# First prompt attention: GpSimd makes a part of each head's mix

## The chip, the core and the metric

The kernel runs on one NeuronCore of a Trainium2 chip. PE (TensorE) multiplies matrices, DVE (VectorE), ACT (ScalarE) and GpSimd (POOL in the profile) work elementwise, SP (SyncE) issues transfers. Each has a queue of its own, worked off in order, and they wait for each other with semaphores. The metric is the time of one execution on the device, in microseconds; lower is better.

## What is computed

The reference runs two decoder layers over a prompt of 1040 rows (16 learned ones and 1024) and over 8 decode sequences. The change touches only the prompt's differential attention of layer 0, 8 heads, causal. Each head has two score matrices, over two halves of its 128 features, each with a softmax of its own; the output uses their difference:

```
p = jax.nn.softmax(jnp.where(mask, s + bias, -jnp.inf), axis=-1)
a = p[:, :, :, 0] - lam * p[:, :, :, 1]
o = jnp.einsum('bhgqk,bkhe->bqhge', a.astype(v.dtype), v)
```

After it each head's output row of 128 is divided by its root mean square, scaled with a gain and multiplied with a SiLU gate. Everything is float32.

## The kernel before, in words

The whole kernel is a sequence of stages: input projection, gated DeltaNet, prompt attention of layer 0 (prefix `aa` in the profile), decode attention and output projection; then layer 1 in the same manner, whose prompt attention (`ac`) comes from the same function with `diff` false and isn't changed.

`prompt_attention` cuts the first 1024 query rows into 8 tiles t = 0 to 7 of 128 rows. Tile t sees nb = t + 1 blocks of 128 keys, so W = 128 (t + 1) columns of scores. One step of work is a pair (tile, head), 64 in all, numbered n = 8 t + h. A helper, `pipeline(first, last, stages)`, writes out each engine's instructions: at step k it calls each stage for n = k - lag, in the order of the list. That list is what sets the order on each engine; no scheduler moves anything.

For a head n:

- PE, `scores` (lag 0, L1739): both halves' scores into PSUM.
- DVE, `maxima` (lag 0, L1889 and L1898): adds the bias, writes the negated scores into `prob[:, n % 2]` (two buffers) and keeps the row minimum of them.
- ACT, `exps` (lag 0, L1797): exponentials in place, with row sums `den`.
- DVE, `combine` (lag 1): the reciprocal of the sums (L1907), the ratio of the halves in one column (L1913), and the mix (L1919): one `scalar_tensor_tensor`, mix = prob1 * ratio + prob0, over all W columns.
- PE, `turn_first` and `turn_rest` (lag 2, L1753): transposes the blocks of the mix; ACT copies them out (L1806).
- PE, `values` (lag 3, L1770); ACT scales the output (L1815).

When a tile's last head (h = 7) has passed, three more stages follow: DVE's `gated` (lag 4: the square L1933, the sum over each head L1934, mean and epsilon L1936 into `rs`, times the gate L1938), GpSimd's `root` (lag 6, L1708: `rs` to the power -0.5, 128 rows by 8), and DVE's `normed` (lag 6, L1945: times that root). On DVE the order in a step is `maxima`, `combine`, `gated`, `normed`. On GpSimd `root` is the only stage. `maxima` of head n waits until the mix of head n - 2 has read its buffer of `prob`.

Of the kernel before, what the change touches and what calls it, by code (L numbers as in the profile page):

```python
# [16 lines left out]
ALU = mybir.AluOpType  # L17
# [3 lines left out]
P = 128  # L21
# [1555 lines left out]
def pipeline(first, last, stages):  # L1577

    for k in range(first, last + max(lag for _, lag in stages)):
        for stage, lag in stages:  # L1580
            if first <= k - lag < last:
                stage(k - lag)


def prompt_attention(nc, m, tok, diff, out_gain, outs):
# [9 lines left out]
    TURN = 2 if diff else 1  # L1595
    tag = "aa" if diff else "ac"
    NEAR = 2 * P
    with ExitStack() as own:
# [3 lines left out]
        prob = sb("prob", [P, 2, NC, L])  # L1602
        mix = sb("mix", [P, 2, L]) if diff else None
# [9 lines left out]
        if not diff:  # L1613
# [2 lines left out]
            equal, rank = sb("equal", [P, wmax]), sb("rank", [P, wmax])  # L1616
            neg, count, left = sb("neg", [P, 1]), sb("count", [P, len(tiles)]), sb("left", [P, len(tiles)])
        names = ("neg_set restored mark_step marked written bias_in bias_mm bias_out gate_in gain_in gain_out scores_mm near_out far_out lowest exp_half "
                 "combined turned probs_out pv_mm o_out rs_out y_ready y_mm y_turned half_set step gated recip_out "
                 "ratio_out")  # L1620
        s = {x: m.sem(f"{tag}_{x}") for x in names.split()}

# [35 lines left out]
        def turn_bank(n, k):  # L1658
            p = heads[n][0]
            return p.turns[(groups_before[n] + k) % len(p.turns)]  # L1660

        def at_tile_end(stage):
            return lambda n: stage(heads[n][0]) if heads[n][1] == H - 1 else None
# [12 lines left out]
        with nc.Block() as block:  # L1676
# [20 lines left out]
            @block.gpsimd  # L1697
            def _(pool):
                if diff:
                    nc.gpsimd.memset(minus_half[:], -0.5).then_inc(s["half_set"], 1)  # L1700
                    pool.wait_ge(s["half_set"], 1)
                    pool.wait_ge(s["gain_in"], 16)
                    nc.gpsimd.tensor_scalar(gain[:], gain[:], 1.0 - LAM_INIT, None, ALU.mult).then_inc(s["gain_out"], 1)

                def root(p):

                    pool.wait_ge(s["rs_out"], 2 * p.t + 1)
                    nc.gpsimd.tensor_tensor(rs[0:p.R], rs[0:p.R], minus_half[0:p.R], ALU.pow).then_inc(s["rs_out"], 1)  # L1708

                if diff:  # L1710
                    pipeline(0, N, [(at_tile_end(root), TURN + 4)])

            @block.tensor
            def _(pe):
                pe.wait_ge(s["bias_in"], 32)
                for k in range(4):
                    last = nc.tensor.matmul(m.ps[:, k, :].rearrange("p (h c) -> p h c", c=NEAR), flip[:],
                                            upside[:, 2 * k:2 * k + 2, :], start=True, stop=True)
                last.then_inc(s["bias_mm"], 1)
                pe.wait_ge(s["bias_out"], 1)  # L1720

                def scores(n):
                    p, h = heads[n]
                    if not diff:
                        if n >= 2:
                            pe.wait_ge(s["lowest"], n - 1)
                        for w in range(0, p.W, 512):
                            w1 = min(w + 512, p.W)
                            last = nc.tensor.matmul(region(n, 0, 0, w, w1), m.qT[:, h, p.q0:p.q0 + p.R],  # L1729
                                                    m.kT[:, h // G, w:w1], start=True, stop=True)  # L1730
                        last.then_inc(s["scores_mm"], 1)
                        return
                    for k, (w0, w1) in enumerate(chunks[n]):
                        unit = chunks_before[n] + k
                        if unit >= 2:
                            unit_read(pe, unit - 2)
                        for c in range(NC):
                            half = slice(64 * c, 64 * c + 64)
                            last = nc.tensor.matmul(region(n, c, k, w0, w1), m.qT[half, h, p.q0:p.q0 + p.R],  # L1739
                                                    m.kT[half, h // G, w0:w1], start=True, stop=True)  # L1740
                        last.then_inc(s["scores_mm"], 1)

                def turn(n, ks):
                    p, h = heads[n]
                    src = mix[:, n % 2] if diff else prob[:, n % 2, 0]
                    pe.wait_ge(s["combined"] if diff else s["exp_half"], n + 1)
                    for k in ks:
                        b0, bn = p.groups[k]
                        used = groups_before[n] + k + 1 - len(p.turns)
                        if used >= 1:  # L1750
                            pe.wait_ge(s["probs_out"], used)
                        for b in range(b0, b0 + bn):
                            last = nc.tensor.transpose(m.ps[:, turn_bank(n, k), (b - b0) * P:(b - b0 + 1) * P],  # L1753
                                                       src[:, b * P:b * P + P], m.ident[:])
                        last.then_inc(s["turned"], 1)

                def turn_first(n):
                    turn(n, range(len(heads[n][0].groups))[:2])

                def turn_rest(n):  # L1760
                    if len(heads[n][0].groups) > 2:
                        turn(n, range(len(heads[n][0].groups))[2:])

                def values(n):
                    p, h = heads[n]
                    pe.wait_ge(s["probs_out"], groups_before[n + 1])
                    if n >= 1:
                        pe.wait_ge(s["o_out"], n)
                    for b in range(p.nb):
                        last = nc.tensor.matmul(out_place(n), probT[:, n % 2, b, 0:p.R],  # L1770
                                                m.v[:, b, h // G * P:h // G * P + P], start=(b == 0),
                                                stop=(b == p.nb - 1))
                    last.then_inc(s["pv_mm"], 1)

                def turn_out(half):
                    def stage(p):
                        pe.wait_ge(s["y_ready"], p.t + 1)
                        if 2 * p.t + half >= 1:
                            pe.wait_ge(s["y_turned"], 2 * p.t + half)
                        for h in range(4):  # L1780
                            last = nc.tensor.transpose(m.ps[:, 7, h * P:h * P + p.R],
                                                       y[0:p.R, (4 * half + h) * P:(4 * half + h + 1) * P],
                                                       m.ident[0:p.R, 0:p.R])
                        last.then_inc(s["y_mm"], 1)
                    return at_tile_end(stage)

                pipeline(0, N, [(scores, 0), (turn_first, TURN), (values, TURN + 1), (turn_rest, TURN),
                                (turn_out(0), TURN + 5), (turn_out(1), TURN + 6)])
# [63 lines left out]
            def _(dve):  # L1852
# [5 lines left out]
                def maxima(n):  # L1858
# [5 lines left out]
                    bias_p = bias[0:p.R, h, at:at + p.W - near]  # L1864
                    if n >= 2 and diff:
                        dve.wait_ge(s["combined"], n - 1)
                    elif n >= 2:
                        dve.wait_ge(s["turned"], groups_before[n - 1])
                    if not diff and p.t >= 2:
# [34 lines left out]
                def combine(n):  # L1904
                    p, h = heads[n]
                    dve.wait_ge(s["exp_half"], NC * (n + 1))
                    nc.vector.reciprocal(inv[0:p.R, n % 4, :], den[0:p.R, n % 4, :]).then_inc(s["recip_out"], 1)  # L1907
                    if not diff:
                        return

                    dve.wait_ge(s["recip_out"], n + 1)
                    r = ratio[0:p.R, n % 2:n % 2 + 1]
                    nc.vector.scalar_tensor_tensor(out=r, in0=inv[0:p.R, n % 4, 1:2], scalar=m.lam[0:p.R, 0:1],  # L1913
                                                   in1=den[0:p.R, n % 4, 0:1], op0=ALU.mult, op1=ALU.mult)\
                        .then_inc(s["ratio_out"], 1)
                    dve.wait_ge(s["ratio_out"], n + 1)
                    if n >= 2:
                        dve.wait_ge(s["turned"], groups_before[n - 1])
                    nc.vector.scalar_tensor_tensor(out=mix[0:p.R, n % 2, 0:p.W], in0=prob[0:p.R, n % 2, 1, 0:p.W],  # L1919
                                                   scalar=r, in1=prob[0:p.R, n % 2, 0, 0:p.W], op0=ALU.mult,  # L1920
                                                   op1=ALU.add).then_inc(s["combined"], 1)

                def gated(p):
# [1312 lines left out]
```

## Time and profile before

| | |
|---|---|
| median of 3 runs | 2581.89 us (2571.91 to 2585.48) |
| the profiled execution, own time | 2584.1 us |
| its span | 2582.4 us |
| mean granted PE clock | 0.91 |
| busy: PE, DVE, ACT, GpSimd | 84%, 45%, 27%, 10% of the span |
| first mix begins, last mix begins | 986.1 us, 1223.3 us |

The shares over the whole span mix stages with different limits. The stage of the change takes some 250 us of the 2582, so it has to be read by itself: in stretches of time, then by groups of instructions, then at single instants. In a row of the timeline the first number is the start, the second how long it took, both in microseconds.

### The profile page before, as it was taken

How to read it: one execution, taken by the hardware profiler on the slowest of the kernel's cores; microseconds unless marked ns; L12 is line 12 of the kernel's file. 1: busy time of each engine (PE TensorE's matmuls, PEld its weight loads, DVE VectorE, ACT ScalarE, POOL GpSimd, SP SyncE). 2: the span in 40 equal slices, each digit the busy share in tenths (PEclk: the TensorE clock that was granted, in tenths of full speed). 3: DMA queues.
4: the chain of work that ended last, by engine and by line, in shares of the span. 5: the costliest groups of instructions: out<-in, count | busy, mean ns of one | idle time of the engine just before them, and what ended most of it. 6: DMA issues, size and time to landing. Idle time of an engine off the chain costs nothing. (4 is left out here: it accounts for less than half of the span.)

```text
span 2582.4 us, 30461 instructions
## 1 busy us (share of the span) xinstructions
PE 2177.9 (84%) x9786; PEld 1315.3 (51%) x9786; DVE 1161.8 (45%) x2439; ACT 685.1 (27%) x1592; POOL 247.3 (10%) x343
## 2 busy tenths in 40 slices
PE   7999999786888876888486999868999958885698
PEld 3444566453777864566253445524644336652333
DVE  1000000657665546899241111177898856630112
ACT  3221000232333334667200111052121136540011
POOL 0000000000433210000331000020000000013200
PEclk9999999898899987899676999989999979986799
DMA  7000110100000012000499101023000020018831
GB/s 252 34 33 33 36 33 16 53 19 12 5 9 5 9 43 76 17 18 9 149 300 302 64 25 57 8 65 115 16 16 24 24 77 26 17 37 263 270 122 41
DMA packets 127685, 176.30 MB, mean 68 GB/s; under 512 B 22944, under 2 KB 97376, under 8 KB 126512
## 3 DMA queue, kind: packets, MB, share of 16 engines
q1 hardware_dynamic: 94392, 127.06, 14.9%
q0 software_dynamic: 10352, 25.36, 3.0%
q10 hardware_dynamic: 22800, 22.13, 2.7%
q8 instruction: 72, 1.18, 0.2%
q14 instruction: 69, 0.57, 0.1%
HBM read 146.03 MB, written 28.56 MB: 68 GB/s over the span
## 5 line engine op out<-in xcount | busy, mean ns | idle before, releaser
L554 PE MATMUL banks<-actT 128*128 128x350 f32 (+1 forms) x960 | 284.3, 459 | 7.8 <-ACTq L564 7.8
L198 PE MATMUL banks<-fr_w,actT 128*128 128x512 f32 (+1 forms) x640 | 239.3, 532 | 0.0
L554 PEld LDWEIGHTS banks<-actT 128*128 128x128 f32 x960 | 183.2, 191 | 108.0 <-ACTq L564 8.0
L481 PE MATMUL banks<-ptg_w,heads 128*128 128x512 f32 (+1 forms) x432 | 185.8, 592 | 1.7 <-ACT heads L428 1.7
L3015 DVE TENSOR_SCALAR_CACHE_REDUCE ch_hits<-c_chosen,ch_cand 128x384 bf16<-128x384 f32 (+1 forms) x186 | 175.9, 946 | 21.2 <-DVE ch_cand L3020 15.4
L198 PEld LDWEIGHTS banks<-fr_w,actT 128*128 128x128 f32 x640 | 114.0, 193 | 126.2 <-issue 126.2
L2463 PE MATMUL banks<-a_pages,actT 128*128 128x512 f32 x384 | 166.3, 593 | 0.0
L481 PEld LDWEIGHTS banks<-ptg_w,heads 128*128 128x128 f32 (+1 forms) x432 | 77.7, 180 | 109.3 <-issue 109.3
L616 PE MATMUL banks<-actT,kv_rows 128*128 128x350 f32 (+1 forms) x384 | 116.9, 463 | 12.2 <-DMA kv_rows<-w_in_e_dram 12.2
L1797 ACT ACTIVATE aa_prob<-aa_prob,aa_mx 128x128 f32<-128x128 f32 (+7 forms) x128 | 98.1, 767 | 101.3 <-DVE aa_mx L1898 101.3
L2463 PEld LDWEIGHTS banks<-a_pages,actT 128*128 128x128 f32 x384 | 72.3, 190 | 88.9 <-issue 88.9
L302 DVE COPY fr_stage<-banks 128x512 f32<-128x512 f32 (+3 forms) x18 | 7.6, 427 | 229.3 <-PE banks L198 222.5
L2463 PE MATMUL banks<-c_pages,actT 128*128 128x512 f32 x256 | 110.1, 592 | 0.0
L616 PEld LDWEIGHTS banks<-actT,kv_rows 128*128 128x128 f32 x384 | 74.2, 193 | 53.2 <-issue 14.5
L1739 PE MATMUL banks<-heads 64*128 64x512 f32 (+3 forms) x384 | 87.0, 558 | 11.6 <-DVE aa_prob L1889 5.5
L571 DVE COPY b_qkvT<-banks 128x350 f32 (+1 forms) x18 | 9.4, 522 | 168.5 <-PE banks L554 168.5
L1770 PE MATMUL banks<-kv_rows,aa_probT 128*128 128x128 f32 x576 | 83.1, 293 | 2.4 <-ACT aa_o L1815 1.9
L1770 PE MATMUL banks<-kv_rows,ac_probT 128*128 128x128 f32 x576 | 79.1, 283 | 2.9 <-ACT ac_o L1815 2.3
L2463 PEld LDWEIGHTS banks<-c_pages,actT 128*128 128x128 f32 x256 | 48.6, 190 | 61.6 <-issue 61.6
L1770 PEld LDWEIGHTS banks<-kv_rows,aa_probT 128*128 128x128 f32 x576 | 75.2, 205 | 6.2 <-ACT aa_probT L1806 3.4
L1729 PE MATMUL banks<-heads 128*128 128x512 f32 (+3 forms) x192 | 74.6, 500 | 2.4 <-DVE ac_bias L1854 2.4
L1770 PEld LDWEIGHTS banks<-kv_rows,ac_probT 128*128 128x128 f32 x576 | 70.9, 195 | 8.9 <-ACT ac_probT L1806 4.5
(520 smaller groups left out, 3484.3 us busy)
## 6 DMA issues: line engine op xcount, KB each, us to landing
tok_rows<-fr_stage SPq DMA_DIRECT2D x8, 1028.0 KB, 3.9
fr_w<-w_in_e_dram SPq DMA_DIRECT2D x8, 1024.0 KB, 24.8
a_pages<-cache_a_k_dram SPq DMA_DIRECT2D x56, 128.0 KB, 2.9
c_pages<-cache_c_k_dram SPq DMA_DIRECT2D x54, 128.0 KB, 3.1
a_pages<-cache_a_k_dram POOLq DMA_DIRECT2D x52, 128.0 KB, 3.2
c_pages<-cache_c_k_dram POOLq DMA_DIRECT2D x49, 128.0 KB, 3.2
actT<-w_in_e_dram SPq DMA_DIRECT2D x6, 1024.0 KB, 5.3
a_pages<-cache_a_v_dram SPq DMA_DIRECT2D x48, 128.0 KB, 4.1
```

The costliest lines, as they stand in the source:

```text
L198: last = nc.tensor.matmul(m.ps[:, j, 0:g[1]], m.actT[:, c, t * P:t * P + P], weights[j][:, c, :], start=(c == 0), stop=(c == KC - 1))
L302: V.tensor_copy(stage[place(t, j), t % 2, starts[j]:starts[j] + groups[j][1]], m.ps[place(t, j), j, 0:groups[j][1]]).then_inc(s["dve_out"], 1)
L481: last = nc.tensor.matmul(m.ps[0:r, j, 0:g[1]], rows[:, slot, c, 0:r], weights[j][:, c, :], start=(c == 0), stop=(c == KC - 1))
L554: last = nc.tensor.matmul(m.ps[:, NS * j + k, 0:tn], wring[:, s, c, j * P:(j + 1) * P], m.actT[:, c, t0:t0 + tn], start=(c == 0), stop=(c ...
L571: copy(part[2][:, bass.ds(4 * i + 2 * s + j, 1), t0:t0 + tn], m.ps[:, NS * j + k, 0:tn]).then_inc(first_out if j == 0 else second_out, 1)
L616: last = nc.tensor.matmul(m.ps[:, bank, 0:tn], wring[:, n % 2, c, bank // NS * P:(bank // NS + 1) * P], m.actT[:, c, t0:t0 + tn], start=(c ...
L1729: last = nc.tensor.matmul(region(n, 0, 0, w, w1), m.qT[:, h, p.q0:p.q0 + p.R], m.kT[:, h // G, w:w1], start=True, stop=True)
L1739: last = nc.tensor.matmul(region(n, c, k, w0, w1), m.qT[half, h, p.q0:p.q0 + p.R], m.kT[half, h // G, w0:w1], start=True, stop=True)
L1770: last = nc.tensor.matmul(out_place(n), probT[:, n % 2, b, 0:p.R], m.v[:, b, h // G * P:h // G * P + P], start=(b == 0), stop=(b == p.nb - 1))
L1797: nc.scalar.activation(dst, dst, ACT.Exp, scale=-1.0, bias=mx[0:p.R, n % 2, 2, c:c + 1], accum_out=den[0:p.R, n % 4, c:c + 1]).then_inc(s[ ...
L2463: last = nc.tensor.matmul(m.ps[0:r, bank + j, :], m.actT[:, c, t * P:t * P + r], wt[:, c, j * 512:(j + 1) * 512], start=(c == 0), stop=(c ...
L3015: ins = V.tensor_scalar(hits[0:r, 0:x.shape[-1]], x[0:r], cand[0:r, j:j + 1].bitcast(F32), None, ALU.is_ge, ALU.add, accum_out=count[0:r, ...
```

## The change

From four key blocks on (tiles 3 to 7) GpSimd computes the first `shared` = 128 * (nb // 4) columns of the mix: 128 columns in tiles 3 to 6, 256 in tile 7. It takes two instructions: multiply the second half by the ratio into `mix`, then add the first half. DVE's mix covers the remaining columns. PE waits for both parts before it transposes, and `maxima` waits for both before it overwrites `prob`.

```diff
+        shared = [P * (p.nb // 4) for p, _ in heads]
+        shared_before = [sum(w > 0 for w in shared[:n]) for n in range(N + 1)]
...
+                def mixed(n):
+
+                    p, h = heads[n]
+                    if not shared[n]:
+                        return
+                    out = mix[0:p.R, n % 2, 0:shared[n]]
+                    pool.wait_ge(s["ratio_out"], n + 1)
+                    if n >= 2:
+                        pool.wait_ge(s["turned"], groups_before[n - 1])
+                    nc.gpsimd.tensor_scalar(out, prob[0:p.R, n % 2, 1, 0:shared[n]], ratio[0:p.R, n % 2:n % 2 + 1],
+                                            None, ALU.mult).then_inc(s["mix_step"], 1)
+                    pool.wait_ge(s["mix_step"], shared_before[n + 1])
+                    nc.gpsimd.tensor_tensor(out, out, prob[0:p.R, n % 2, 0, 0:shared[n]], ALU.add)\
+                        .then_inc(s["shared"], 1)
+
                 if diff:
-                    pipeline(0, N, [(at_tile_end(root), TURN + 4)])
+                    pipeline(0, N, [(mixed, 1), (at_tile_end(root), TURN + 4)])
...
                     pe.wait_ge(s["combined"] if diff else s["exp_half"], n + 1)
+                    if diff and shared[n]:
+                        pe.wait_ge(s["shared"], shared_before[n + 1])
...
                     if n >= 2 and diff:
                         dve.wait_ge(s["combined"], n - 1)
+                        if shared[n - 2]:
+                            dve.wait_ge(s["shared"], shared_before[n - 1])
...
-                    nc.vector.scalar_tensor_tensor(out=mix[0:p.R, n % 2, 0:p.W], in0=prob[0:p.R, n % 2, 1, 0:p.W],
-                                                   scalar=r, in1=prob[0:p.R, n % 2, 0, 0:p.W], op0=ALU.mult,
+                    w0 = shared[n]
+                    nc.vector.scalar_tensor_tensor(out=mix[0:p.R, n % 2, w0:p.W], in0=prob[0:p.R, n % 2, 1, w0:p.W],
+                                                   scalar=r, in1=prob[0:p.R, n % 2, 0, w0:p.W], op0=ALU.mult,
                                                    op1=ALU.add).then_inc(s["combined"], 1)
```

GpSimd's queue in this stage before the change, from the constant for the root to the end of the stage; a repeated row is counted at its end (x8):

```order
L1697 UNCONDITIONAL_BRANCH
L1700 MEMSET aa_minus_half 128x8
L1703 TENSOR_SCALAR aa_gain<-aa_gain 128x1
L1708 TENSOR_TENSOR aa_rs<-aa_rs,aa_minus_half 128x8 x8
L1676 UNCONDITIONAL_BRANCH
```

The same queue after it, up to the root of tile 2 (lines below L1661 are shifted; L1708 is now L1711):

```order
L1711 TENSOR_TENSOR aa_rs<-aa_rs,aa_minus_half 128x8 x2
L1722 TENSOR_SCALAR aa_mix<-aa_prob,aa_ratio 128x128
L1725 TENSOR_TENSOR aa_mix<-aa_mix,aa_prob 128x128
L1722 TENSOR_SCALAR aa_mix<-aa_prob,aa_ratio 128x128
L1725 TENSOR_TENSOR aa_mix<-aa_mix,aa_prob 128x128
L1722 TENSOR_SCALAR aa_mix<-aa_prob,aa_ratio 128x128
L1725 TENSOR_TENSOR aa_mix<-aa_mix,aa_prob 128x128
L1722 TENSOR_SCALAR aa_mix<-aa_prob,aa_ratio 128x128
L1725 TENSOR_TENSOR aa_mix<-aa_mix,aa_prob 128x128
L1722 TENSOR_SCALAR aa_mix<-aa_prob,aa_ratio 128x128
L1725 TENSOR_TENSOR aa_mix<-aa_mix,aa_prob 128x128
L1711 TENSOR_TENSOR aa_rs<-aa_rs,aa_minus_half 128x8
```

The roots of tiles 0 and 1 come first; that of tile 2 stands behind the five pairs of the heads 0 to 4 of tile 3, and the roots of tiles 3 to 6 stand in the same place in the next tile. The root of tile 7 is behind all pairs.

DVE's queue in tile 4, around the `normed` of tile 3, before the change:

```order
L1898 ISA aa_mx 128x1
L1907 RECIPROCAL aa_inv<-aa_den 128x2
L1913 SCALAR_TENSOR_TENSOR aa_ratio<-aa_inv,lam,aa_den 128x1
L1919 SCALAR_TENSOR_TENSOR aa_mix<-aa_prob,aa_ratio 128x640
L1945 TENSOR_TENSOR aa_y<-aa_y,aa_rs 128x1024
L1889 TENSOR_SCALAR aa_prob,aa_mx<-banks 128x128 x2
```

And after the change:

```order
L1920 ISA aa_mx 128x1
L1929 RECIPROCAL aa_inv<-aa_den 128x2
L1935 SCALAR_TENSOR_TENSOR aa_ratio<-aa_inv,lam,aa_den 128x1
L1942 SCALAR_TENSOR_TENSOR aa_mix<-aa_prob,aa_ratio 128x512
L1968 TENSOR_TENSOR aa_y<-aa_y,aa_rs 128x1024
L1911 TENSOR_SCALAR aa_prob,aa_mx<-banks 128x128 x2
```

Nothing moved on DVE; only the mix is 128 columns shorter.

## Rows read from the trace of the kernel before

**Rows 1.** Stretches: length; PE, PEld, DVE, ACT, POOL busy; PE clock; DMA share; GB/s
```profile
1056.00:1082.00 26.00, 22.07 (x128) 14.63 (x128) 22.98 (x90) 15.40 (x40) 2.54 (x1) 0.87 0.06 21
...
1186.00:1225.00 39.00, 33.67 (x235) 24.68 (x234) 37.28 (x113) 27.59 (x56) 2.54 (x1) 1.00 0.00 1
...
1060.00:1225.00 165.00, 141.91 (x946) 100.82 (x947) 155.89 (x544) 113.86 (x258) 10.91 (x5) 0.97 0.04 14
```
**Rows 2.** DVE's groups, 1060 to 1225 us: busy, mean ns, idle before
```profile
L1889 DVE TENSOR_SCALAR_CACHE_REDUCE aa_prob<-banks 128x256 f32<-128x256 f32 (+3 forms) x70 | 31.1, 482 | 5.4 <-PE banks L1739 4.7
...
L1945 DVE TENSOR_TENSOR aa_y<-aa_y,aa_rs 128x1024 f32<-128x1024 f32 x5 | 6.1, 1218 | 0.0
```
**Rows 3.** Groups by shape: the mix
```profile
L1919 DVE SCALAR_TENSOR_TENSOR aa_mix<-aa_prob,aa_ratio 128x1024 f32<-128x1024 f32 x8 | 10.3, 1284 | 0.3
...
L1919 DVE SCALAR_TENSOR_TENSOR aa_mix<-aa_prob,aa_ratio 128x384 f32<-128x384 f32 x8 | 4.9, 618 | 0.5 <-DVE aa_ratio L1913 0.2
```
**Rows 4.** Timeline of DVE in tile 5: ratio, mix and what follows
```profile
1127.65 0.22 DVE L1913 SCALAR_TENSOR_TENSOR aa_ratio<-aa_inv,lam,aa_den 128x1 f32<-128x1 f32 x1
1127.90 1.02 DVE L1919 SCALAR_TENSOR_TENSOR aa_mix<-aa_prob,aa_ratio 128x768 f32<-128x768 f32 x1
1128.95 0.42 DVE L1889 TENSOR_SCALAR_CACHE_REDUCE aa_prob<-banks 128x256 f32<-128x256 f32 x1
...
1131.72 1.02 DVE L1919 SCALAR_TENSOR_TENSOR aa_mix<-aa_prob,aa_ratio 128x768 f32<-128x768 f32 x1
1132.65 1.22 DVE L1945 TENSOR_TENSOR aa_y<-aa_y,aa_rs 128x1024 f32<-128x1024 f32 x1
```
**Rows 5.** Groups by shape: GpSimd's own instructions of the whole span
```profile
L945 POOL TENSOR_TENSOR dp_low_up<-dp_low_up,b_gates 128x256 f32<-128x256 f32 x16 | 9.8, 612 | 1.3
...
L960 POOL TENSOR_TENSOR dp_ors<-dp_ors,dp_minus_half 128x4 f32<-128x4 f32 x8 | 8.1, 1011 | 0.7
L957 POOL TENSOR_SCALAR dp_ors<-dp_oss 128x4 f32<-128x4 f32 x8 | 1.5, 192 | 45.7 <-ACT dp_y L1028 45.7
...
L2060 POOL TENSOR_TENSOR la_q<-heads,halves_wide 128x64 f32<-128x64 f32 x4 | 1.2, 324 | 5.4 <-POOLq L1676 5.4
```
**Rows 6.** Timeline in the DeltaNet stage, then groups of the same DVE shape
```profile
723.71 2.85 POOL L952 TENSOR_TENSOR actT<-dp_N_NT,dp_masks 128x1024 f32<-128x1024 f32 x1 [12.67 <-ACT dp_N_NT L1006]
...
724.28 2.83 DVE L1115 TENSOR_TENSOR dp_D<-dp_N_NT,dp_masks 128x512 f32<-128x512 f32 x1
...
L1115 DVE TENSOR_TENSOR dp_D<-dp_N_NT,dp_masks 128x512 f32<-128x512 f32 x16 | 27.8, 1776 | 11.1 <-ACT dp_N_NT L1006 11.0
...
L1134 DVE TENSOR_TENSOR dp_G<-dp_G,dp_N 128x512 f32<-128x512 f32 x16 | 10.3, 682 | 0.0
```
**Rows 7.** Timeline in the DeltaNet stage: GpSimd behind DVE, then alone
```profile
705.48 0.68 DVE L1164 TENSOR_TENSOR dp_y<-dp_y,dp_ors 128x512 f32<-128x512 f32 x1
...
705.76 1.54 POOL L942 TENSOR_TENSOR dp_low_up<-dp_decay,dp_masks 128x512 f32<-128x512 f32 x1 [5.29 <-ACT dp_decay L988]
707.37 0.61 POOL L945 TENSOR_TENSOR dp_low_up<-dp_low_up,b_gates 128x256 f32<-128x256 f32 x1
707.94 1.27 POOL L942 TENSOR_TENSOR dp_low_up<-dp_decay,dp_masks 128x512 f32<-128x512 f32 x1
```
**Rows 8.** Timeline of DVE and GpSimd at the root: tiles 3 and 7
```profile
1089.50 0.17 DVE L1936 TENSOR_SCALAR aa_rs<-aa_oss 128x8 f32<-128x8 f32 x1
1089.58 1.22 DVE L1938 TENSOR_TENSOR aa_y<-aa_o,aa_gate 128x1024 f32<-128x1024 f32 x1
1089.75 2.54 POOL L1708 TENSOR_TENSOR aa_rs<-aa_rs,aa_minus_half 128x8 f32<-128x8 f32 x1 [29.00 <-DVE aa_rs L1936]
...
1234.71 2.54 POOL L1708 TENSOR_TENSOR aa_rs<-aa_rs,aa_minus_half 128x8 f32<-128x8 f32 x1 [30.10 <-DVE aa_rs L1936]
1237.29 1.22 DVE L1945 TENSOR_TENSOR aa_y<-aa_y,aa_rs 128x1024 f32<-128x1024 f32 x1 [1.53 <-POOL aa_rs L1708]
```
**Rows 9.** Timeline of PE in tile 5: scores, with a wait ahead of them
```profile
1125.97 0.70 PE L1739 MATMUL banks<-heads 64*128 64x256 f32 x4 [1.47 <-DVE aa_prob L1889]
```

More of the change, by code:

```diff
@@ L1618, in prompt_attention @@
         names = ("neg_set restored mark_step marked written bias_in bias_mm bias_out gate_in gain_in gain_out scores_mm near_out far_out lowest exp_half "
-                 "combined turned probs_out pv_mm o_out rs_out y_ready y_mm y_turned half_set step gated recip_out "
+                 "combined shared mix_step turned probs_out pv_mm o_out rs_out y_ready y_mm y_turned half_set step gated recip_out "
                  "ratio_out")
```

## The prediction

> **What bounds the kernel here.** I read the views in this order: the table of stretches, the groups of instructions of the stage, the order of GpSimd's instructions, and then single instants of the timeline. Each tile has eight heads, and the change acts from tile 3 on; tile 3 begins near 1056 us, tile 7 ends at 1225. The reader is to see in [rows 1] that from 1060 to 1225 us DVE is busy for 155.9 of 165 us (94%), PE for 141.9 (86%), ACT for 113.9 (69%), GpSimd for 10.9. So DVE paces the tiles 3 to 7. Of its idle time only 4.7 us are waits for PE's scores [rows 2]; the rest are the gaps of some 0.03 us between instructions that depend on each other. A microsecond of DVE's time is worth nearly a microsecond of the kernel here, in both directions.
>
> In DVE's queue a head goes: minima of head k, reciprocal and ratio of head k-1, mix of head k-1, minima of head k+1. The last of these writes the buffer of `prob` that the mix of head k-1 reads (two buffers), so it already waits for that mix, and it starts 0.03 us behind its end (1127.90 + 1.02, next at 1128.95 [rows 4]). After the change it also waits for `shared`, GpSimd's second pass of the same head. Nothing stands between the two in DVE's queue: GpSimd has just the length of DVE's own mix to finish.
>
> **What goes.** A mix takes 618 ns for 384 columns and 1284 for 1024, five steps further [rows 3]: 0.133 us per 128 columns. Tiles 3 to 6 give up 128 columns (32 heads by 0.133 = 4.3 us), tile 7 gives up 256 (8 by 0.265 = 2.1 us). 6.4 us is all that the edit can bring.
>
> **What GpSimd's passes cost.** No row shows either shape. The add of two inputs lies between 0.32 us (64 columns) and 0.61 (256) [rows 5]; a straight line gives 0.42 for 128, and 256 columns are 0.61. For the multiply by a column the nearest rows are 0.19 us (4 columns, one input) and the two-input prices as the upper end; I take 0.30 for 128 (0.19 to 0.42) and 0.40 for 256 (0.19 to 0.61). The Trainium skill (GPSIMD Engine Reference, Engine selection) calls one-input work roughly line-rate, which at the 1.2 GHz that it gives would be an estimate of 0.11 us of streaming for 128 columns, so a multiply near 0.30; no run here shows it. GpSimd begins 0.08 us after the DVE instruction that releases it (1089.50 + 0.17 against 1089.75), has 0.07 us between two that depend on each other (705.76 + 1.54 against 707.37), and DVE starts 0.04 us after it (1234.71 + 2.54 against 1237.29) [rows 7, 8].
>
> **Do the two engines run beside each other?** This decides the term. At 724.28 us DVE begins a 128x512 tensor_tensor with both inputs in SBUF while GpSimd is inside its own 2.85 us one (from 723.71): DVE's takes 2.83 us and ends at 727.11, 0.55 us behind GpSimd's end, where the same shape takes 0.68 otherwise. Over 16 of this line the mean is 1776 ns, against 682 of a line that no work of GpSimd meets [rows 6]. The other way about, GpSimd's 128x512 takes 1.54 us when DVE's two-input instruction (705.48 to 706.16) still runs at its start, and 1.27 without (707.94): 0.40 us of overlap costs 0.27, so some 0.13 of its start-up is hidden [rows 7]. The one that comes second stands. The mix is such an instruction, with both halves of `prob` in SBUF. The Trainium skill has a rule for it (SBUF — State Buffer, Who interferes with whom): a DVE instruction with two SBUF inputs contends with a GpSimd instruction that reads SBUF, and the later one fully blocks; the trace agrees with 2.83 for 0.68 us.
>
> The ratio releases both. DVE's mix starts 0.03 us after it [rows 4], GpSimd 0.08 after it, so DVE is first. GpSimd's multiply then ends 0.30 - 0.13 = 0.17 us behind DVE's part; add 0.07, the add of 0.42, and 0.04 until DVE goes on: 0.70 where it was 0.03. **Plain heads of 128:** 0.67 - 0.13 = +0.54 us each. **Of 256 (tile 7):** 0.27 + 0.07 + 0.61 + 0.04 - 0.03 - 0.27 = +0.70. If GpSimd came first, DVE would stand for the multiply and GpSimd's add for DVE's part; that sum is the same within 0.1 us.
>
> **The root that was moved.** GpSimd's queue had nothing but eight `pow` of 128x8, each issued as soon as DVE's `rs` was there. Now the `pow` of tiles 2 to 6 stands behind the passes of the first five heads of the next tile, by the order shown above, while DVE's `normed` (L1945) still stands directly behind the fifth mix. Before, the five `normed` of the stretch have no idle time before them, and the only wait, 1.53 us, is that of the last tile [rows 2, 8]. Now DVE ends its fifth mix, then waits for multiply, add and `pow`. A `pow` lasts 2.54 us in all eight rows, but always with DVE's 1.22 us two-input multiply ahead of it by 0.17; by the 0.13 above, 0.92 of it would be standing, so 1.62 alone; twice the 1.01 of the four-column one is 2.02 [rows 5, 8]. I take 1.7 (1.6 to 2.54). `normed` used to start 0.09 us before the mix's end (1131.72 + 1.02 against 1132.65 [rows 4]). So 0.17 + 0.07 + 0.42 + 1.7 + 0.04 + 0.09 - 0.13 = 2.36 us, four times, and 2.5 in tile 7: 11.9 us.
>
> **Heads with the gated step.** Five mixes (the third of tiles 3 to 7) are followed by four instructions of `gated`, 3.8 us, under which GpSimd's add is hidden; the multiply may hold up the first of them by 0.17 to 0.27, about what the shorter mix saves: 0 (-1 to +2 us together).
>
> **Sum.** 40 heads less five gated and five with the root leave 24 plain ones in tiles 3 to 6 and six in tile 7: 24 x 0.54 = 13.0, 6 x 0.70 = 4.2, 0, 11.9: 29.1 us. A part vanishes in the 4.7 us in which DVE waits for PE; half of it, 2.3. PE's transposes wait for the last part of a mix too, but stand behind scores in PE's queue, and PE has 14% to spare. Net +27 us on the profiled run's 2584.1, so 2611. The median of the runs shown is 2.2 us lower; against it, 2609.
>
> **Rivals.**
> *No blocking for these shapes* (the multiply has one SBUF input, and no row shows that against DVE). For it: only that missing row; against it: the pairs in [rows 6, 7], and the add has two SBUF inputs anyway. Counted from the ratio's end DVE goes on after 0.08 + 0.30 + 0.07 + 0.42 + 0.04 = 0.91 us, instead of 0.81 to 1.21 in tiles 3 to 6 (0.03 + the mix + 0.03), and after 1.20 instead of 1.34 in tile 7. Over the plain and gated heads that is -2 to -3 us; the root remains, some 1.7 us five times, +8.5. Together +6: 2588, no change that can be told.
> *PE's clock falls.* PE's share drops from 86% to 141.9 / (165 + 27) = 74%, with five more stops of 2 us. In tile 3 (1056 to 1082 us), at a PE share of 85%, the granted clock is 0.87 [rows 1]: 6.8 us of it at 1.2 GHz (0.13 of 26 us, doubled). If each of five stops brings such a piece, PE falls 3.4 us behind and has 1.8 in hand: +1.6 to 2 us each, 8 to 10 in all: 2618. For it: those rows; against it: tile 7 runs at 1.00 at 86%, and tile 5 holds PE waits of 1.47 us [rows 1, 9].
> *Not slower:* no blocking and quick passes. It takes place in the same wait for `shared`: with 0.19, 0.32 and a `pow` of 1.01 us, the low ends of [rows 5], the chain is 0.70 us and ends inside DVE's own part from tile 4 on, so 5.5 us are kept over the plain and gated heads and the root costs 4.1: -1.4 us, 2580. With such passes it decides from a `pow` below 1.3 us (1.4 / 5 above 1.01). Even then 0.5% faster is out of reach, since that is 12.9 us and the edit holds 6.4.
> That the change does not do what it says I leave out: the shorter mixes and 40 pairs of passes stand in the order.
>
> **Chances.** Below 0.5% (12.9 us) a difference can't be told from none in this kernel. Forecast 0.60; clock 0.20; no blocking 0.13; not slower 0.07. The slower side gets the first two, 0.80; the same side the others but 0.02, kept for something unseen. Range: down towards the no-blocking case, and up to a `pow` of 2.54 (+4) with passes at 0.42 and 0.61 (+5) or the clock (+9): 2590 to 2627.
>
> **What would show it.** In the profile of the changed kernel: DVE's share in the stage falls to about 80%, and each of 30 minima (L1911 of the new numbering) waits about 0.7 us for GpSimd's add; GpSimd's multiply of 128 columns shows about 0.17 us plus the length of DVE's mix, not 0.3; five `normed` (L1968) wait 2.4 us for a `pow` (L1711) that itself takes about 1.7. The blocking step is wrong if the multiply takes 0.3 us beside the mix; the root step is wrong if `normed` doesn't wait; the whole is wrong if DVE's part is stretched instead, or if the stage (from 1060 to 1225 us) grows by less than 15 us.

## The result, and the profile after

The changed kernel takes 2616.21 us (median of 3 runs, 2613.58 to 2617.59) against 2581.89: a ratio of 1.0133 with a 95% interval of 1.0091 to 1.0174. A second set of runs on another occasion gave 2616.53 against 2583.21, ratio 1.0129, interval 1.0114 to 1.0145. The forecast was slower, 2609 in a range of 2590 to 2627. The profiled execution took 2613.58 us, its span 2611.9, 29.5 us more than before.

The stage first. This is the stretch of the changed kernel that answers to the last row of [rows 1] (length; busy time of PE, PEld, DVE, ACT, POOL with instructions; PE clock; DMA; GB/s):

```profile
1060.00:1262.00 202.00, 150.81 (x959) 105.39 (x958) 151.19 (x548) 114.58 (x258) 81.47 (x79) 0.95 0.03 11
```

The last mix begins 36 us later than before, while DVE's work in it has shrunk: 151.2 us busy of 202, 75% where it was 94%. GpSimd has 81 us. So time was not added to an engine's work; it stands between pieces of it. What DVE waited for (total us, times, longest), 1050 to 1260 us:

```profile
DVE aa_prob L1911 <- POOL aa_mix L1725: 30.6, 25, 1.7
DVE aa_y L1968 <- POOL aa_rs L1711: 13.9, 5, 3.3
DVE aa_prob L1911 <- PE banks L1757: 3.4, 3, 1.1
```

The first two lines are 44.5 us, and [rows 2] had no such line. All three are 47.9; less the 6.4 that the shorter mixes save and the 4.7 us of waits for PE that were there before, 36.8 are left. GpSimd's groups by shape (busy, mean ns, idle before):

```profile
L1722 POOL TENSOR_SCALAR aa_mix<-aa_prob,aa_ratio 128x128 f32<-128x128 f32 x32 | 43.5, 1358 | 112.4 <-DVE aa_ratio L1935 112.4
...
L1711 POOL TENSOR_TENSOR aa_rs<-aa_rs,aa_minus_half 128x8 f32<-128x8 f32 x8 | 16.0, 2003 | 60.8 <-DVE aa_rs L1959 60.8
L1722 POOL TENSOR_SCALAR aa_mix<-aa_prob,aa_ratio 128x256 f32<-128x256 f32 x8 | 15.0, 1878 | 26.4 <-DVE aa_ratio L1935 26.3
L1725 POOL TENSOR_TENSOR aa_mix<-aa_mix,aa_prob 128x128 f32<-128x128 f32 x32 | 14.6, 455 | 2.7
```

A multiply of 128 columns shows 1358 ns in the mean, three times the add behind it, which has one input more. Three heads of tile 4 tell why. A plain head first, DVE and GpSimd (start, us):

```profile
1099.67 0.22 DVE L1935 SCALAR_TENSOR_TENSOR aa_ratio<-aa_inv,lam,aa_den 128x1 f32<-128x1 f32 x1
1099.92 0.75 DVE L1942 SCALAR_TENSOR_TENSOR aa_mix<-aa_prob,aa_ratio 128x512 f32<-128x512 f32 x1
...
1101.79 0.29 DVE L1911 TENSOR_SCALAR_CACHE_REDUCE aa_prob<-banks 128x128 f32<-128x128 f32 x1 [1.12 <-PE banks L1757]
```

```profile
1099.98 1.16 POOL L1722 TENSOR_SCALAR aa_mix<-aa_prob,aa_ratio 128x128 f32<-128x128 f32 x1 [4.13 <-DVE aa_ratio L1935]
1101.23 0.46 POOL L1725 TENSOR_TENSOR aa_mix<-aa_mix,aa_prob 128x128 f32<-128x128 f32 x1
```

DVE's part of the mix keeps its 0.75 us. GpSimd's multiply starts 0.06 us after it and ends at 1101.14, 0.47 us behind DVE's end. The add follows 0.09 us later and ends at 1101.69; DVE goes on at 1101.79, 1.12 us after its own part, where it was 0.03 [rows 4]. (The row names PE as the releaser, because PE's scores were also ready only shortly before; GpSimd's add ended 0.10 us ahead of the start, as in the 25 heads that the list above counts.) The multiply's length follows DVE's part: 1.03, 1.16, 1.29 and 1.43 us in tiles 3 to 6, always 0.47 to 0.49 us behind it.

The head with the root, same tile:

```profile
1104.29 0.75 DVE L1942 SCALAR_TENSOR_TENSOR aa_mix<-aa_prob,aa_ratio 128x512 f32<-128x512 f32 x1
1104.35 1.16 POOL L1722 TENSOR_SCALAR aa_mix<-aa_prob,aa_ratio 128x128 f32<-128x128 f32 x1 [2.67 <-DVE aa_ratio L1935]
...
1105.59 0.46 POOL L1725 TENSOR_TENSOR aa_mix<-aa_mix,aa_prob 128x128 f32<-128x128 f32 x1
1106.01 1.67 POOL L1711 TENSOR_TENSOR aa_rs<-aa_rs,aa_minus_half 128x8 f32<-128x8 f32 x1
...
1107.71 1.22 DVE L1968 TENSOR_TENSOR aa_y<-aa_y,aa_rs 128x1024 f32<-128x1024 f32 x1 [2.67 <-POOL aa_rs L1711]
```

Multiply, add and `pow` stand in a row, and `normed` waits 2.67 us for them. The `pow` takes 1.67 us here, not the 2.54 of [rows 8]: now no DVE instruction with two SBUF inputs runs beside it.

And the head with the gated step, where nothing is lost:

```profile
1093.05 0.75 DVE L1942 SCALAR_TENSOR_TENSOR aa_mix<-aa_prob,aa_ratio 128x512 f32<-128x512 f32 x1
1093.11 2.21 POOL L1722 TENSOR_SCALAR aa_mix<-aa_prob,aa_ratio 128x128 f32<-128x128 f32 x1 [2.67 <-DVE aa_ratio L1935]
1093.71 1.22 DVE L1956 TENSOR_TENSOR aa_y<-aa_o 128x1024 f32<-128x1024 f32 x1
```

The square L1956 has two SBUF inputs (it reads `o` twice) and stands directly behind the mix in DVE's queue. It takes its full-speed 1.22 us, and the multiply that was already waiting waits for it too: 2.21 us, ending 0.39 us behind the square. DVE still has three instructions of `gated` before the next minima, so GpSimd is done in time.

**By classes of heads.** From start to start of DVE's mixes in the two traces, the periods that lie inside tiles 3 to 7 grew by these sums (us):

| heads | periods | forecast | measured | again in the second profile |
|---|---|---|---|---|
| plain, tiles 3 to 6 | 24 | 13.0 | 20.0 | 20.0 |
| plain, tile 7 | 5 (6 forecast) | 4.2 | 6.0 | 6.0 |
| with the root | 5 | 11.9 | 11.7 | 11.6 |
| with the gated step | 5 | 0 | -0.7 | -0.7 |
| DVE's old waits for PE | | -2.3 | in the above | |
| sum | 39 | 26.8 | 37.0 | 37.0 |

The stage costs 37 us in both profiles of the changed kernel to 0.1 us, but the spans differ by 29.5 and 33.6 us from the kernel before. Counted by PE's matmuls from the first on, the delay is 37.5 and 38.1 us shortly behind the stage (at 1266 us of the kernel before), 31.7 and 35.5 behind the decode attention (1445 us), and 30.8 and 35.3 at the last matmul. A kernel whose stage was not longer shows such a step too (e6_no_share, below: +5.1 us at the first place, -0.6 at the second): the later stages scatter by some microseconds from run to run. A good part of the step belongs to the one profile of the kernel before: from DVE's first write of `sa_vnew` (1285.9 us there) to its first of `md_h` it takes 133.4 us, and 127.3 to 131.7 in all ten other profiles, whatever their stage did. So the spans put the changed kernel's delay too low; the medians do not rest on that profile. Scatter of the later stages, and not the stage, limits what they can tell.

### The profile page after: what moved, and what is told of

Its sections match the earlier page's. It is cut to its first block and busy times, and to the rows that moved or that the text cites. A ratio compares the mean times of both kernels' runs of the same rounds, so it can differ in the third digit from the quotient of the medians.

```text
span 2611.9 us, 30581 instructions
## 1 busy us (share of the span) xinstructions
PE 2178.1 (83%) x9786; PEld 1315.2 (50%) x9786; DVE 1155.8 (44%) x2439; ACT 685.4 (26%) x1592; POOL 322.1 (12%) x423
## 5 line engine op out<-in xcount | busy, mean ns | idle before, releaser
L1773 PE MATMUL banks<-ident,aa_mix 128*128 128x128 f32 x288 | 49.1, 301 | 56.2 <-POOL aa_mix L1725 28.4
L1773 PEld LDWEIGHTS banks<-ident,aa_mix 128*128 128x128 f32 x288 | 33.1, 149 | 100.8 <-issue 81.1
```

## The experiments

Nine runs follow. For each, "stage" is the growth from the first to the last mix, in one profile, against the kernel before (237.2 us there); the changed kernel has +35.5 us, 37.0 in tiles 3 to 7 and -1.5 in tiles 0 to 2, which the change doesn't touch. That -1.5 is in e5, e6 and e9 too, while e1, e3, e4 and e8 show 0 to -0.1 there, so a "stage" is to be read to 1.5 us; the sums by class leave these tiles out.

**e1_root_early.** The root two steps earlier in GpSimd's queue.

```diff
-                    pipeline(0, N, [(mixed, 1), (at_tile_end(root), TURN + 4)])
+                    pipeline(0, N, [(mixed, 1), (at_tile_end(root), TURN + 2)])
```

> The change with one thing else: GpSimd's root comes two steps earlier in its queue (lag 4 instead of 6), ahead of the passes of the heads 3 and 4 of the next tile. Nothing is left out. In the changed kernel, five times per run, DVE's normed waits behind its mix for multiply, add and pow (2.67 us in tile 4) and the minima follow behind normed. Theory (the root's place costs): normed follows the mix at once, the multiply then also waits for normed, and the minima wait about 1.0 us as in a plain head; saved per tile 2.67 + 0.09 - 1.03 = 1.7 us, in all 8.6 us: median about 2607, none of the five normed waits. Rival (the pow is only moved, and DVE stands elsewhere for it, or PE's chain sets the tile's end): 0 to 2 us, 2614 to 2616.

Measured: 2612.68 us (ratio to before 1.0115, 1.0098 to 1.0132); stage +29.1 us. The five heads with the root now cost 3.8 us in place of 11.7; every other class is unchanged to 0.1 us. In the profile the fifth head of tile 4 reads:

```profile
1104.05 0.75 DVE L1942 SCALAR_TENSOR_TENSOR aa_mix<-aa_prob,aa_ratio 128x512 f32<-128x512 f32 x1
1104.11 2.21 POOL L1722 TENSOR_SCALAR aa_mix<-aa_prob,aa_ratio 128x128 f32<-128x128 f32 x1 [2.67 <-DVE aa_ratio L1935]
1104.72 1.22 DVE L1968 TENSOR_TENSOR aa_y<-aa_y,aa_rs 128x1024 f32<-128x1024 f32 x1
...
1106.41 0.45 POOL L1725 TENSOR_TENSOR aa_mix<-aa_mix,aa_prob 128x128 f32<-128x128 f32 x1
```

`normed` follows the mix at once. The saving of 7.8 us in the class is close to the 8.6 expected: 1.64 us in each of four tiles, for 1.73, and 1.28 in tile 4, where DVE goes on only 1.39 us after `normed`. The 3.8 us that are left are the chain of a plain head, less DVE's old waits for PE. The medians moved by 3.5 to 3.9 us only, to 2612.68 where the theory had said about 2607 and the rival 2614 to 2616, with intervals that overlap; by them alone the step would not be shown.

**e8_root_late.** The other side of it: the kernel before, with only the root delayed.

```diff
                     pool.wait_ge(s["rs_out"], 2 * p.t + 1)
+                    if 2 <= p.t <= 6:
+                        pool.wait_ge(s["ratio_out"], H * (p.t + 1) + 5)
```

> The kernel before, in which only the root of tiles 2 to 6 also waits for the ratio of the fifth head of the next tile, so that it starts where the change lets it start at the earliest; GpSimd makes no part of a mix, nothing is left out. It shows the root's place by itself. Theory (normed stands directly behind the fifth mix and waits for the pow): the pow, 1.67 us by itself, stands for DVE's mix, ends 1.54 us behind it, and normed starts 1.66 us later than in the kernel before, five times, in tile 3 less by PE's wait: 7 to 8 us, 2589 to 2590. Rival (DVE's stop of this size is made up by PE running ahead): 0 to 3 us.

Measured: the root heads cost 6.2 us, all other classes -0.3 to 0; stage +5.8. The median is 2585.15 against 2583.21, ratio 1.0008, interval 0.9999 to 1.0017: 2 us, at most 4.4 by the interval, where I expected 7 to 8; the time is within the rival's 0 to 3. In the profile the mechanism stands as expected (tile 5):

```profile
1133.44 1.02 DVE L1921 SCALAR_TENSOR_TENSOR aa_mix<-aa_prob,aa_ratio 128x768 f32<-128x768 f32 x1
1133.55 2.40 POOL L1710 TENSOR_TENSOR aa_rs<-aa_rs,aa_minus_half 128x8 f32<-128x8 f32 x1 [33.83 <-DVE aa_ratio L1915]
1135.98 1.22 DVE L1947 TENSOR_TENSOR aa_y<-aa_y,aa_rs 128x1024 f32<-128x1024 f32 x1 [1.53 <-POOL aa_rs L1710]
```

The `pow` of 1.67 us takes 2.13, 2.27, 2.40, 2.54 and 2.67 us as DVE's mix beside it gets longer by 0.13 from tile to tile, and `normed` waits 1.5 us. Of the 1.6 us all reach the period in tiles 5 to 7, but only 0.3 and 1.0 in tiles 3 and 4. What absorbs the rest is DVE's waits for PE that the kernel before has behind just these two `normed`, 1.22 and 0.44 us:

```profile
1066.97 0.42 DVE L1889 TENSOR_SCALAR_CACHE_REDUCE aa_prob<-banks 128x256 f32<-128x256 f32 x1 [1.22 <-PE banks L1739]
...
1099.08 0.29 DVE L1889 TENSOR_SCALAR_CACHE_REDUCE aa_prob<-banks 128x128 f32<-128x128 f32 x1 [0.44 <-PE banks L1739]
```

The stage shows the place of the root; the whole kernel does not show it clear of the noise, and that the medians grew less than the stage's 5.8 us is left unexplained.

**e2_serial.** With the early root, DVE's part of the mix waits for GpSimd's add, so that each pass runs alone.

```diff
                     w0 = shared[n]
+                    if w0:
+                        dve.wait_ge(s["shared"], shared_before[n + 1])
```

> The root early as in e1_root_early, and DVE's own part of the mix waits for GpSimd's add of the same head, so that the two engines never read for the mix at the same time. Nothing is left out. It shows how long GpSimd's passes last by themselves. Theory A (the multiply itself is slow, about 0.59 us for 128 columns and 0.9 for 256, and 0.13 of it was hidden while it stood): the multiply shows 0.55 to 0.62 us, period of a plain head 0.2 us longer than in e1, whole kernel +6 to +8 us against e1. Theory B (the multiply takes the 0.30 us that I took, and the rest of the 0.46 us behind DVE's mix is a cost of handing over): the multiply shows about 0.30, the period is 0.1 us shorter than in e1, whole kernel -2 to -4 us. Theory C (no standing at all, the multiply takes 1.03 to 1.43 us by itself): it still shows that.

Measured: 2628.07 us in one run, stage +46.7. GpSimd's groups:

```profile
L1722 POOL TENSOR_SCALAR aa_mix<-aa_prob,aa_ratio 128x128 f32<-128x128 f32 x32 | 19.4, 606 | 123.2 <-DVE aa_ratio L1935 123.2
L1725 POOL TENSOR_TENSOR aa_mix<-aa_mix,aa_prob 128x128 f32<-128x128 f32 x32 | 14.6, 456 | 2.7
L1722 POOL TENSOR_SCALAR aa_mix<-aa_prob,aa_ratio 128x256 f32<-128x256 f32 x8 | 7.4, 926 | 31.6 <-DVE aa_ratio L1935 31.6
L1725 POOL TENSOR_TENSOR aa_mix<-aa_mix,aa_prob 128x256 f32<-128x256 f32 x8 | 5.8, 728 | 0.7
```

Alone, the multiply takes 0.606 us for 128 columns and 0.926 for 256. Theory A holds for the multiply, B (0.30) and C (1.03 and more) fall. 0.606 - 0.13 of hidden start-up is 0.476, which is the 0.47 us by which it ended behind DVE's part. The whole took 15 us more than e1, twice what I expected: the periods of plain heads grew by 0.25 us, but I had not counted that the passes, now ahead of the mix, are no longer covered by `gated` (7.3 us for the five heads).

**e7_serial_imm.** The same, with a constant for the ratio's column.

```diff
-                    nc.gpsimd.tensor_scalar(out, prob[0:p.R, n % 2, 1, 0:shared[n]], ratio[0:p.R, n % 2:n % 2 + 1],
-                                            None, ALU.mult).then_inc(s["mix_step"], 1)
+                    nc.gpsimd.tensor_scalar(out, prob[0:p.R, n % 2, 1, 0:shared[n]], -0.5, None, ALU.mult).then_inc(s["mix_step"], 1)
```

> e2_serial with GpSimd's multiply by the constant -0.5 in place of the ratio's column. Left out: the ratio in GpSimd's columns. In e2 the multiply of 128 columns takes 0.606 us, more than the add of two tensors (0.456). Theory (the scalar from a column in SBUF costs the difference): about 0.30 us for 128 columns and 0.4 for 256. Rival (a multiply with one input simply takes that long): 0.606 again.

Measured: 2620.03 us in one run, stage +42.0. GpSimd's multiplies:

```profile
L1722 POOL TENSOR_SCALAR aa_mix<-aa_prob 128x128 f32<-128x128 f32 x32 | 17.0, 531 | 122.7 <-DVE aa_ratio L1934 122.7
...
L1722 POOL TENSOR_SCALAR aa_mix<-aa_prob 128x256 f32<-128x256 f32 x8 | 6.8, 851 | 31.5 <-DVE aa_ratio L1934 31.5
```

The column costs 0.075 us of the 0.606, not the 0.30 that the theory asked for; the rival is nearly right. A multiply with one input takes 0.531 us for 128 columns by itself and 0.32 per further 128.

**e3_one_input.** DVE's part is an instruction with one SBUF input (with the early root).

```diff
+                    if w0:
+                        nc.vector.tensor_scalar(mix[0:p.R, n % 2, w0:p.W], prob[0:p.R, n % 2, 1, w0:p.W], -1.0, LOW,
+                                                ALU.mult, ALU.min, accum_out=spare[0:p.R, n:n + 1])\
+                            .then_inc(s["combined"], 1)
+                        return
```

> The root early as in e1_root_early, and in tiles 3 to 7 DVE's part of the mix is replaced by one instruction with one SBUF input: it multiplies the second half with a constant and keeps a row minimum. Left out: the ratio and the addition of the first half in DVE's columns. GpSimd's passes are unchanged and start beside it. Theory (what makes GpSimd stand is DVE's second SBUF input): the multiply of 128 columns takes its own time, 0.55 to 0.62 us by theory A of e2_serial (0.30 by B), in tile 3 as in tile 6, instead of 1.03 to 1.43. Rival (any DVE instruction that reads SBUF holds GpSimd up, or the time beside DVE is GpSimd's own): it still grows from 1.03 to 1.43 with the width of DVE's part.

Measured: 2589.54 us in one run, stage +8.8. GpSimd's multiply of 128 columns:

```profile
L1723 POOL TENSOR_SCALAR aa_mix<-aa_prob,aa_ratio 128x128 f32<-128x128 f32 x32 | 19.3, 604 | 99.7 <-DVE aa_ratio L1936 99.7
```

0.604 us in the mean, 0.602 the least and the median over both shapes, in tile 3 as in tile 6, with DVE's instruction of 0.55 to 0.95 us beside it on the same tensor. The edit also took the ratio's column and the operation away from DVE's instruction, so by itself it leaves open which of these had held GpSimd up. DVE's square settles it: it has two SBUF inputs and no column, and beside it GpSimd's add (0.46 us, 0.73 in tile 7) shows 1.26 to 1.61 in tiles 3 to 5 and 7. In tile 6 the add was 0.13 us ahead of the square; there it keeps its 0.46, and the square takes 1.41 in place of 1.22 us:

```profile
1163.73 1.41 DVE L1962 TENSOR_TENSOR aa_y<-aa_o 128x1024 f32<-128x1024 f32 x1
```

So what holds GpSimd up is DVE's second SBUF input. As for the time, two engines that run side by side would still have left a loss, since the chain of 0.60 + 0.09 + 0.46 + 0.10 us is longer than DVE's part.

**e4_three_bufs.** Three buffers of `prob` (four ratios), with the early root.

```diff
-        prob = sb("prob", [P, 2, NC, L])
+        BUFS = 3 if diff else 2
+        prob = sb("prob", [P, BUFS, NC, L])
...
                         dve.wait_ge(s["combined"], n - 1)
-                        if shared[n - 2]:
-                            dve.wait_ge(s["shared"], shared_before[n - 1])
+                        if n >= 3 and shared[n - 3]:
+                            dve.wait_ge(s["shared"], shared_before[n - 2])
```

> The root early as in e1_root_early, and prob has three buffers instead of two in this stage (the ratio four), so that DVE's minima of head k+1 wait for GpSimd's add of head k-2, not of head k-1. Nothing is left out. Theory (the whole loss is DVE's wait for GpSimd in one buffer's reuse): no wait of DVE for GpSimd is left, plain periods are 0.13 us (tile 7: 0.26) shorter than in the kernel before, and the kernel takes about 5 us less than before, 2577. Rival 1 (PE's transposes, which wait for the add 0.9 us after DVE's mix, now set the pace): 2582 to 2590. Rival 2 (GpSimd's reads slow DVE's minima too, which have one SBUF input): the minima with the bias take more than 0.48 us, 2585 or more.

Measured: 2582.00 against 2582.51, ratio 0.9997 (0.9988 to 1.0007); stage +3.7. Against e1_root_early, 30.7 us are gone in the medians, 25.5 of them in tiles 3 to 7 (29.1 to 3.6), with nothing but the buffer that DVE had to wait for. The expected gain did not come, and three of DVE's waits for GpSimd are left where the theory had none. The waits of DVE and of PE, 1050 to 1275 us:

```profile
DVE aa_prob L1912 <- PE banks L1758: 9.4, 13, 1.9
...
DVE aa_prob L1912 <- POOL aa_mix L1726: 3.5, 3, 1.3
```

```profile
PE banks L1774 <- POOL aa_mix L1726: 16.2, 19, 1.9
```

Rival 1 holds, at the lower edge of its 2582 to 2590: PE's transposes wait for the add, and DVE for PE (9.4 us, where the kernel before has 5.0 over the same stage). Where neither happens, a period of tile 4 is 3.28 us, 0.14 below the 3.42 of before. Rival 2 falls: DVE's minima with the bias keep 0.48 us while GpSimd's add runs beside them.

**e5_last_block and e6_no_share.** GpSimd makes the last columns, PE transposes in two parts; and the same without GpSimd.

```diff
-        shared = [P * (p.nb // 4) for p, _ in heads]
+        shared = [(P * (p.nb // 4) if p.nb > 4 else 0) for p, _ in heads]
...
-                    out = mix[0:p.R, n % 2, 0:shared[n]]
+                    w0 = p.W - shared[n]
+                    out = mix[0:p.R, n % 2, w0:p.W]
...
                     for k in ks:
+                        if diff and shared[n] and k == len(p.groups) - 1:
+                            pe.wait_ge(s["shared"], shared_before[n + 1])
...
-                    turn(n, range(len(heads[n][0].groups))[:2])
+                    turn(n, range(len(heads[n][0].groups))[:FIRST])
```

`FIRST` is 1 here, one group of up to four blocks. e6 differs from e5 by `shared = [0 for p, _ in heads]` alone.

> On top of e4_three_bufs: GpSimd makes the last 128 columns of a mix (256 in tile 7) instead of the first, from five key blocks on, and PE transposes the first four blocks before the values product and the rest behind it, so that only the second part waits for GpSimd's add. Nothing is left out. Theory (in e4 PE's wait of 16 us for the add gave back what DVE had saved): PE's waits for the add are under 3 us, the plain periods are 0.13 us (0.26 in tile 7) below those of e6_no_share, and the kernel takes 3 to 5 us less than that one. Rival (PE, at 86%, is the pace by itself as soon as DVE is shortened): the same time as e6_no_share within 1 us.

> The control of e5_last_block: its three buffers, its split of the transposes and its early root, but DVE makes the whole mix and GpSimd none of it. Nothing is left out. The theory that buffers and the split do nothing by themselves expects the time of the kernel before within 2 us, 2582; the rival, that the split of the transposes alone keeps PE busier, expects 2 to 6 us less; if the split delays the values product, 2 to 4 us more.

Measured: e5 2582.04 (ratio to before 1.0000, 0.9991 to 1.0010), e6 2582.36 (1.0004, 0.9994 to 1.0014). Among PE's longest waits in e5 there is none for the add. The periods show what little there is: in tile 4 3.28 to 3.29 us in e5 against 3.41 to 3.42 in e6, but single periods of 4.26 (tile 4) and 4.95 us (tile 5) stand between them where e6 has 4.02 and 4.78; the stage is 234.6 us against 236.6. DVE waits 5.9 us for PE in both. So of 5 us that the edit could save, 2 arrive in the stage and none can be told in the kernel; that PE is the next limit is the reading that fits, not one that a run isolates. The theory of e5 is half right: PE's waits and the periods came, the 3 to 5 us did not, and the rival's "within 1 us" holds for the medians. Of e6 the theory holds: buffers and split by themselves leave the time within 1 us of the kernel before. No version beats the kernel before measurably.

**e9_change_again.** The changed kernel once more, unedited.

> The changed kernel once more, on one chip with e8_root_late and the kernel before, to narrow its interval. In the first profile the stage took 36 us more and the whole span 29.5 us. Theory (the 6 us between them are the scatter of the later stages, which have their own): 31 to 37 us over the kernel before, and in this profile the difference of the stage is again 35 to 37 us whatever the whole is. Rival (a later stage gives back 6 us each time because it waits for transfers): 28 to 31 us over it.

Measured: 33.3 us over the kernel before (ratio 1.0129, 1.0114 to 1.0145, or 29.4 to 37.5 us), stage +35.5 again, all classes as in the table. The interval reaches into the rival's 28 to 31, so it is the trace that speaks against it: not 6 but 2.8 us were given back, 38.1 us of delay behind the stage and 35.3 at the last matmul.

## Why the prediction was right, and where it was off

**The number.** The medians grew by 34.3 and 33.3 us, where the forecast had 27. At 2616 the time lies nearer to the 2618 of the clock rival than to 2609, yet it was not the clock. The range held it partly by luck: its upper side was room for a `pow` of 2.54 us, for passes of 0.42 and 0.61 us and for the clock, and what filled it was a multiply slower than the range had allowed for.

**DVE paces the stage, a microsecond of it is one of the kernel.** Right, nearly: 35.5 us from the first to the last mix went with 33 to 34 us of kernel. What made the stage longer was DVE standing still, at 75% busy (80% forecast). The stretches of [rows 1] start too late for the stage, at 1056 and 1060 us: tile 3's first mix is at 1049.0. It mattered little; DVE waits for PE for 5.0 us from 1050 us on, against 4.7 from 1060.

**The two engines do not run beside each other.** Right, by e3: with one SBUF input on DVE the multiply takes 0.604 us, with two it ends 0.47 us behind DVE's part whatever the width. The rival *no blocking* falls with it. DVE was first in every head, as the 0.03 and 0.08 us had said.

**The price of the multiply** is the term that was mis-sized: I took 0.30 us for 128 columns and 0.40 for 256, and e2 shows 0.606 and 0.926, both outside the upper ends (0.42, 0.61) that I had borrowed from the two-input instruction. I had assumed that one input can't cost more than two. On GpSimd it does: 0.606 against 0.456 for the add. The rest of the plain head's chain was near: add 0.456 for 0.42, 0.09 for 0.07 between the passes, 0.10 for 0.04 until DVE goes on. By these, a plain head of 128 costs 0.54 + 0.31 + 0.04 + 0.02 + 0.06 = 0.97 us; the periods of tile 4 say 4.37 - 3.42 = 0.95. In tile 7 it is 6.02 - 4.62 = 1.40 for the 0.70 of the forecast. The plain heads came to 26.0 us for 17.2: 8.8 of the 10.2 us that the sum lacked.

**The root.** Right in place; the size, 11.7 us for 11.9, is two errors that cancel. The `pow` is 1.67 us for 1.7, but behind a multiply that ends later `normed` waits 2.67 us, 3.26 in tile 7, and a head with the root costs 2.62 and 3.09 us in tiles 5 to 7 where 2.36 and 2.5 were forecast. In tiles 3 and 4 it costs only 1.31 and 2.01, because DVE's waits of 1.22 and 0.44 us for PE vanished in it. What hangs on the order of the queue is 7.8 us of the 11.7 (e1 takes it away; e8, without the passes, puts 6.2 into the stage of the kernel before). The `pow` alone is 1.67 us because its 2.54 us in [rows 8] were 1.67 plus the 0.87 us for which DVE's two-input multiply held it up.

**The gated heads** cost nothing, as forecast, and even kept DVE's saving (-0.7 us), because DVE's square went ahead of the waiting multiply.

**DVE's old waits for PE** absorbed more than was forecast. 24 plain heads at 0.95 would be 22.8 us, and 20.0 were measured: 2.8. The root heads of tiles 3 and 4 add 1.9. Together that is all of the 4.7 us, where the forecast took half, 2.3.

**PE's clock** did not decide. The granted clock is 0.95 over tiles 3 to 7 with PE at 75% (0.97 before), but the growth is accounted for without it: a plain head waits 1.11 us where it waited 0.03, with a mix shorter by 0.13, which gives the measured 0.95, and the plain periods of a tile repeat to 0.01 us (6.02, 6.02, 6.03 in tile 7).

**Not slower** falls with the multiply's price and the blocking.

## What to carry to other kernels

Before work is given to a second engine, ask who waits for its result first. Here the helper's chain of two passes had the length of the pacing engine's own instruction to hide in, and a buffer that is reused at once turned every overrun into a wait; a third buffer took back 25 us of the stage's loss, and 31 in the medians (e4). Work that is put into a queue also delays what stood there alone: a `pow` that only the last tile had waited for cost 8 us of the stage through its place. And beside a DVE instruction with two SBUF inputs, GpSimd's time is to be added to it, not laid beside it.

## What the runs showed of the hardware

- GpSimd's tensor_scalar on float32, one SBUF input: 0.531 us for 128x128 and 0.851 for 128x256 with a constant, 0.606 and 0.926 with a scalar from a column; its tensor_tensor add 0.456 and 0.728. One input is the slower one. The Trainium skill (GPSIMD Engine Reference, Engine selection) calls one-input work roughly line-rate; here 128 further columns take 0.32 us, 2.5 ns each, and the measurement decides.
- About 0.13 to 0.22 us of a GpSimd instruction's start are not held up: the multiply ends 0.47 us behind DVE's part and 0.39 behind the square, being 0.606 alone; the `pow` ends 1.49 us behind the mix (1135.95 against 1134.46), being 1.67 alone.
- In this stage a DVE instruction with two SBUF inputs that follows directly behind another goes ahead of a GpSimd instruction already waiting (2.21 us for a multiply of 0.606, DVE's square unstretched at 1.22; so in all 5 gated heads, and in e1 in 10). The Trainium skill (SBUF — State Buffer, Who interferes with whom) says that the first to issue blocks the other fully; here the multiply was issued 0.60 us before the square and still came behind it. The DeltaNet stage of the kernel before shows the other order: GpSimd's instruction of 723.71 comes while DVE's first of the same kind runs (the row below), and then DVE's second, begun at 724.28, stands for GpSimd's and takes 2.83 us [rows 6]. What decides between an instruction that waits and the next one of the engine that runs stays open; the runs do not isolate it.

```profile
723.67 0.69 DVE L1115 TENSOR_TENSOR dp_D<-dp_N_NT,dp_masks 128x512 f32<-128x512 f32 x1 [1.57 <-ACT dp_N_NT L1006]
```
